# State-space products of a hybrid layer on eight cores: which engine makes the low halves, and in which order ScalarE works at a product's end

**Profiler page.** One profiled execution on the slowest core, in us unless ns is written; L12 is line 12 of the kernel. 1 busy time (PEld: TensorE's weight loads), 2 busy tenths in 40 slices (PEclk: granted clock), 3 DMA queues, 4 the chain that ended last, 5 costly groups with the idle time before them and its releaser, 6 DMA issues.

```text
span 1647.0 us, 17427 instructions; the slowest of 8 cores (1637.2 to 1647.0 us)
## 1 busy us (share of the span) xinstructions
PE 1488.3 (90%) x6780; PEld 1202.1 (73%) x6780; DVE 895.9 (54%) x999; ACT 615.7 (37%) x762; POOL 782.7 (48%) x373
## 2 busy tenths in 40 slices
PE   3639999999999799999899999999889989988897
PEld 1328888888887688887678888778777877766675
DVE  5863556665222564237843334455555555767775
ACT  4433333333333321124442233334333424455664
POOL 1776777776675433334442323133223322156696
PEclk9769999999999899999999999999999999989899
DMA  9205666665324733213211110322212211277693
GB/s 295 73 25 158 184 185 189 175 203 178 97 77 133 233 107 103 74 58 87 89 64 51 65 39 26 115 77 78 89 64 77 81 60 64 91 254 270 229 341 129
DMA packets 53537, 205.52 MB, mean 125 GB/s; under 512 B 5968, under 2 KB 7120, under 8 KB 45392
## 3 DMA queue, kind: packets, MB, share of 16 engines
q1 hardware_dynamic: 53456, 204.41, 39.0%
HBM read 191.81 MB, written 12.58 MB: 124 GB/s over the span
## 4 chain that ended last, share of the span: by engine, by line
PE 75%; DVE 10%; ACT 4%; issue 3%; DMA 2%; POOL 1%; ACTq 0%; SPq 0%; DVEq 0%
PE psG L768 11%; PE psG L770 11%; PE psG L769 11%; PE psG L849 8%; PE psG L850 8%; PE psG L851 8%; PE psS L754 3%; DVE act_t L1912 2%; PE psG L1133 2%; DMA hid_raw<-hid_keep 1%; PE psU L1028 1%; PE psU L956 1%; PE psG L1135 1%; PE psG L1134 1%; PE psU L994 1%
## 5 line engine op out<-in xcount | busy, mean ns | idle before, releaser
L2163 POOL TENSOR_TENSOR w_lo<-w_raw,w_hi 128x1024 fp32r<-128x1024 f32 (+1 forms) x68 | 155.8, 2291 | 469.2 <-ACT w_hi L1173 469.2
L849 PE MATMUL psG<-set_hi,w_l 128*128 128x512 f32 x616 | 245.3, 398 | 42.9 <-DVE g0a L1750 29.4
L768 PE MATMUL psG<-h_hi,w_lo 128*128 128x512 f32 x592 | 251.0, 424 | 3.6 <-POOL w_lo L2163 1.7
L2186 POOL TENSOR_TENSOR w_l<-w_x,w_h 128x1024 fp32r<-128x1024 f32 (+1 forms) x88 | 191.9, 2181 | 122.2 <-ACT w_h L1208 122.2
L850 PE MATMUL psG<-set_lo,w_h 128*128 128x512 f32 x616 | 241.5, 392 | 0.0
L851 PE MATMUL psG<-set_hi,w_h 128*128 128x512 f32 x616 | 241.2, 392 | 0.0
L770 PE MATMUL psG<-h_hi,w_hi 128*128 128x512 f32 x592 | 235.5, 398 | 0.0
L769 PE MATMUL psG<-h_lo,w_hi 128*128 128x512 f32 x592 | 235.5, 398 | 0.0
L2243 POOL TENSOR_TENSOR piece_lo<-piece_raw,piece_hi 128x768 fp32r<-128x768 f32 (+1 forms) x53 | 151.4, 2881 | 81.9 <-ACT piece_hi L1448 81.8
L849 PEld LDWEIGHTS psG<-set_hi,w_l 128*128 128x128 f32 x616 | 116.8, 190 | 69.6 <-issue 43.7
L1173 ACT ACTIVATE w_hi<-w_raw 128x1024 fp32r<-128x1024 f32 (+1 forms) x69 | 69.6, 1009 | 249.2 <-PE psG L770 236.8
(11 more groups left out here) (300 smaller groups left out, 2554.3 us busy)
## 6 DMA issues: line engine op xcount, KB each, us to landing
piece_raw<-in_w_pieces SPq DMA_DIRECT2D x51, 1024.0 KB, 7.2
ada<-in_w_ada SPq DMA_DIRECT2D x56, 512.0 KB, 6.6
w_x<-in_w_gu SPq DMA_DIRECT2D x44, 512.0 KB, 7.8
w_raw<-in_w_win SPq DMA_DIRECT2D x37, 512.0 KB, 3.6
side_raw<-in_w_side SPq DMA_DIRECT2D x24, 512.0 KB, 4.2
hid_raw<-hid_keep SPq DMA_DIRECT2D x22, 512.0 KB, 7.0
ada_start<-in_w_ada SPq DMA_DIRECT2D x8, 1024.0 KB, 24.4
w_raw<-in_w_dn SPq DMA_DIRECT2D x16, 512.0 KB, 5.2
```

Source lines behind the costliest of these rows:

```text
L768: mm(out_, w_lo[:, j, k, :], hk[:, half(t)], start=(k == 0), stop=False)
L849: mm(out_, wl[:, k], s_hi[j][:, k], start=first, stop=False, skip_group_check=not opens)
L2163: g.tensor_tensor(w_lo[:, n % 2, 0:kt], w_raw[:, n % 2, 0:kt], w_hi[:, n % 2, 0:kt].bitcast(F32), ALU.subtract).then_inc(w_lo_done, 1)
L2186: g.tensor_tensor(lo, src, hi.bitcast(F32), ALU.subtract).then_inc(s_glo, 1)
```

**Old kernel.**

| what | value |
|---|---|
| median of the runs | 1655.47 us |
| lowest run | 1651.57 us |
| profiled execution: its own time | 1648.82 us |
| its span on core 6, from first to last instruction | 1647.0 us |
| spans of the eight cores | 1637.2 to 1647.0 us |
| TensorE matmuls busy in the span | 1488.3 us, 90% |
| VectorE, ScalarE, GpSimd busy | 895.9, 615.7, 782.7 us |
| stretch of the state-space part | from about 1016 to about 1430 us |

**Task.**

```python
h = mod(rms(x), c)
[q | k | v | z | xBC | dt | gates] = h @ W_in
xBC = silu(causal_depthwise_conv(xBC, width 4) + bias)
x, B, C = split(xBC)                     # 2048, 8 x 128, 8 x 128 columns
y_ssd = ssd_chunked(x, dt, a, B, C)      # 8 groups of 4 heads of 64, state 128, chunk 128
y_ssd = rmsnorm((y_ssd + d_skip * x) * silu(z)) @ W_ssd_out
x = x + g2 * ((sigmoid(gate0) * y_att + sigmoid(gate1) * y_ssd) @ W_mix)
```

**Change tried.** It touches the state-space products alone.

- **GpSimd** makes the weights' low halves up to product 46 only, and no side low half any more.
- **VectorE** makes the low halves of products 47 to 68, `weight_lo`, at the start of its work for each product, which is behind the convolution of the product before; and those of all 24 side pieces, `side_low`: the second piece of a product C right behind the weight, the other pieces just ahead of the convolution of the product before the one that uses them.
- **ScalarE** rounds a q = 1 side piece ahead of the wait for the product's end, then copies the product, then rounds the weight, then the q = 3 side piece.
- **SyncE** waits for own_lo, GpSimd's copy, ahead of loading piece 2 of the tail; GpSimd's weights had implied that.

```diff
@@ SyncE
                 if p == 2:
                     sp.wait_ge(w_used, NB)
+                    sp.wait_ge(s_own_lo, 1)
@@ ScalarE, for n in range(N_DT, NB)
                     run(side_work(n, u))
-                split(n + 2)
-                for s in side_pieces(n + 1):
+                if n < N_X0:
+                    split(n + 2)
+                for s in side_pieces(n + 1, 1):
                     side_split(s)
...
                     fn(conv_in[:, t % 2, HALO:], src, ACT.Copy).then_inc(freed[b], 1)
+                    split(n + 2)
+                    for s in side_pieces(n + 1, 3):
+                        side_split(s)
                 run(side_work(n, 3))
@@ VectorE
+            def weight_lo(n):
+                if n >= NB:
+                    return
+                dve.wait_ge(w_hi_done, n + 1)
+                if n == N_X0 + 2:
+                    dve.wait_ge(w_lo_done, N_X0 + 2)
+                v.tensor_tensor(w_lo[:, n % 2], w_raw[:, n % 2], w_hi[:, n % 2].bitcast(F32), ALU.subtract).then_inc(w_lo_done, 1)
+
+            def side_low(s):
+                dve.wait_ge(side_hi_done, s + 1)
+                v.tensor_tensor(side_lo[s % 2][:], side_raw[:, s % SIDE_RING], side_hi[s % 2][:].bitcast(F32),
+                                ALU.subtract).then_inc(side_lo_done, 1)
+
             for n in range(N_DT, NB):
+                if n > N_X0:
+                    weight_lo(n + 1)
+                    for s in side_pieces(n, 3):
+                        side_low(s)
...
                     ch.link(ins)
+                for s in side_pieces(n + 1, 1):
+                    side_low(s)
                 run(side_work(n, 3))
                 if n >= N_X0:
                     conv(n - N_X0)
@@ GpSimd
-                split(n + 2)
-                for s in side_pieces(n + 1):
-                    pool.wait_ge(side_hi_done, s + 1)
-                    g.tensor_tensor(side_lo[s % 2][:], side_raw[:, s % SIDE_RING], side_hi[s % 2][:].bitcast(F32),
-                                    ALU.subtract).then_inc(side_lo_done, 1)
+                if n < N_X0:
+                    split(n + 2)
```

**Forecast.** TensorE was taken to bound the kernel, losing time to waits for act_t and a lowered clock. Pauses of 29.4 us plus 11 us of clock took 1648.82 to 1608.4; 2.75 added gave 1611, range 1599 to 1634.

**Effect.** New time over old: 0.9744, so faster.

The changed kernel took 1614.71 us in the median of four runs (1608.12 to 1704.73); the kernel before took 1653.52 us beside it. The ratio is 0.9744, with a 95% interval of 0.9715 to 0.9773: faster by 2.6%. (In some executions of every kernel here, the one before included, two or more cores show a lower granted clock and take longer; the ratios leave the plainest of these out and the medians do not, so a ratio is not the quotient of two medians, and a median can lie some us high for that alone.) The forecast was 1611, in a range of 1599 to 1634. The profiled execution took 1608.12 us, against a sum of 1608.4 before the 2.75 us were added; its core 5 is shown.

What follows compares the result with a forecast made beforehand.

Steps and rivals of the forecast that it cites:

- ScalarE's order: In product B, one side rounding moves ahead of the product's end, so ScalarE's copy ends 2.2 us earlier, at 1256.75.
- The spare time: In product C, act_t is ready for the transposes 1.7 us before they are due, so the 3.74 us pause goes.
- The convolution and the new subtraction: On VectorE, side subtraction 1.23 us, then edge columns 0.18, first tap 0.75 and other taps 3.93 us, ending at 1262.06.
- The upper bounds: On VectorE, side subtraction up to 2.4 us; edge and first tap at means of 1.07 and 2.31 us, or unchanged.
- Weights: VectorE makes a weight's low half by 1263.3, the next product starts no earlier than 1269.3: 6.0 us of cover.
- The sum: State-space part: 29.4 us of pauses and 11 us of slow clock, together 40.4 us, taking 1648.82 to 1608.4.
- the clock: TensorE's granted clock, at 0.50 behind pauses in the state-space part, recovers to 1.00, giving back 11 us.
- The rule weighed ahead: VectorE and GpSimd share an SBUF port, so shifting work between them might not help: about 1651 us.
- the first: The pause in product C shrinks but stays: a gain of 20 to 30 us, 1621 to 1631; chance 0.12.
- the second: TensorE's pauses go but its slow clock doesn't: a gain of 29.4 us, 1622; chance 0.08.
- the third: No gain: VectorE trades waiting on GpSimd for equal work, or the change misses its place: 1648 to 1655; chance 0.08.
- the fourth: Slower: VectorE's queue stands still behind the side subtraction, awaiting ScalarE's mid-product rounding: 1682 us; chance 0.06.

Runs made afterwards that it cites:

- the useless work on GpSimd: Changed kernel plus, in groups 1 to 7, as many GpSimd subtractions as before, into own_lo, results unused and nobody waiting: 1633.74 us, ratio 0.9842.
- the engine alone: Changed kernel with ScalarE back in its old order, VectorE still making the low halves: 1606.95 us, ratio 0.9747.
- the order alone: Changed kernel with GpSimd making all state-space low halves as before, ScalarE keeping its new order: 1628.71 us, ratio 0.9878.
- third run: The changed kernel unaltered, timed beside two versions with the tail's low halves on VectorE: 1627.08 us, ratio 0.9781.
- the same move in the next stage: Changed kernel with the tail's low halves all on VectorE, none on GpSimd: 1606.11 us, ratio 0.9663; timed again, 1590.79 us, ratio 0.9624.
- all subtractions first: Changed kernel with VectorE's weight and second side subtractions also ahead of the convolution of the product just ended: 1611.44 us, ratio 0.9777.
- three more: Changed kernel with each mid-product side subtraction on VectorE done four times over, ahead of the convolution: 1627.28 us, ratio 0.9801.

**Why the prediction was right, and where it missed.**

- **What bounds the part, and why.** Six pauses, behind an act_t that GpSimd's work makes late: the useless work on GpSimd brought them back, at 2.3 us, with nothing waiting for it, and without it they were gone.
- **ScalarE's order.** From cT's end to the copy's end 1.87 us, predicted 1.95; from there to the table load's end the block lasts 7.57, predicted 7.68. The spare time was 1.6 us, reckoned as in the prediction, which said 1.7. But the change has two halves, and the prediction reckoned them in one chain without asking what each gives. Its own terms would have told: edge and tap together lose 1.85 + 2.08 = 3.93 us, a little more than the 3.74 us of the pause. The runs show that the engine alone gives the whole gain and the order alone 1.2%, or 18.7 of this part's 42.0 us; the two halves don't add up. The kernel would have gained as much had this step been left out, so what the prediction got right there did not decide the time.
- **The convolution and the new subtraction.** Edge 0.18, tap 0.75, side_lo 1.22 us: the uncontended ends were the right ones to take. The upper bounds never came, but for one edge operation of 1.00 us among 24.
- **VectorE's load.** It was to stay about 55% busy; it is at 61% of the stretch (223.41 of 364), because its work hardly shrank (229.73 to 223.41) while the stretch did. It cost nothing.
- **Weights.** w_lo is there at 1239.81 and the next product ends near 1245.9: 6.1 us of cover, predicted 6.0. The weight subtraction five times over agrees.
- **The sum.** 40.4 us were forecast, and the profiled execution is 40.7 us shorter. The terms are less exact than that: this part is 42.0 us shorter, and what stands ahead of it and behind it together 1.3 us longer, where nothing was forecast, so a part of the hit is luck. Within the part, TensorE's idle time was put at 29.4 us; it fell from 29.7 to 0.5 us, by 29.2. The term that was too small is the clock: 11 us were read from means rounded to hundredths. In the kernel before the clock stood at its lower level behind each of the six pauses, 6.9 us behind the first, in the line below, and 3.4 us behind each of the others, 23.9 us in all, which cost 12.0 us. The two make 41.2 us; 0.8 stay open.

```profile
1103.00:1109.90 6.90, 5.95 (x18) 5.07 (x19) 1.09 (x1) 1.09 (x2) 0.00 (x0) 0.51 0.00 0
```
- **Behind the last product** nothing was forecast to change. From the last copy to the end it is 219.7 us, 1.8 more than before, and in this execution the clock was 0.81 for 60 us of it:

```profile
1500.00:1560.00 60.00, 60.00 (x239) 49.65 (x238) 37.70 (x37) 40.16 (x37) 57.29 (x19) 0.81 0.96 316
```

In the changed kernel's third run it was 1.00 there (1500 to 1550), with 217.1 us behind the last copy. So this is not the change's doing, and the two tails, one with the low clock and one without, differ by 2.6 us; the DMA engines are at 0.96 in both.
- **The step from the profiled execution to the median.** I added 2.75 us, the distance of before's lowest run. The median of the four runs, 1614.71, lies 6.6 us above the profiled execution and so 3.7 us above 1611, but one of the four took 1704.73 us. The middle one of the other three, 1610.35, lies 2.2 us above the profiled execution. So the step was about right, and the 3.7 us say nothing against the sum.
- **The rule weighed ahead** (the Trainium skill, Perfetto Trace Analysis, Optimizing Scalar/DVE Operations), that moving work between VectorE and GpSimd might not help, would have left about 1651. The engine alone took 1606.95. The durations beside GpSimd's work agree with its reason, the shared port; but here that speaks for the move, since VectorE's total hardly changes and the late chain no longer meets GpSimd's work.

The rivals: no pause was left (the first), the clock recovered (the second), the move was no mere trade (the third), and VectorE's wait for the side rounding, put the convolution 0.3 us behind the copy's end, which SiLU's wait for ScalarE covered (the fourth).

**What to carry to other kernels.**

A short instruction whose duration ranges tenfold (0.18 to 2.04 us for 21 columns) may be held up by another engine, as here; look for what ends when it ends. Cost the move by the path: equal totals on two engines say nothing about the time if one of them holds up what the bounding engine waits for. And try each half of a change alone: here one half gave all the gain and the other, by itself, not quite half of it, and the same move in the next stage gave 16 us more in the profiled execution.

**What the runs showed of the hardware that I had not expected.**

- A short pause of TensorE does not by itself lower the clock. Over 1016 to 1380 it stayed at 1.00 with pauses of 0.72 us (all subtractions first) and of 1.5 us (three more); with 2.3 us (useless work on GpSimd) it was 0.98, with 3.0 us (the order alone) 0.99, and with 3.7 us 0.95 to 0.97. On none of the eight cores did it fall in the part with 0.72 or 1.5 us; it fell behind all six pauses of 3.7 us, and behind some of those of 2.3 and 3.0 us and not behind others of the same length. So the length alone doesn't settle it between these.
- GpSimd's subtractions lengthen the three taps too, from 3.93 to 5.93 us; in the kernel before, they had run behind GpSimd's work.
- A subtraction divided between VectorE and GpSimd is slower than the whole on VectorE: 3.10 us and up to 3.14, against 2.29.
